# Order of work on three engines in the chunk loop of a hybrid decoder layer

**Profiler page.** How to read it: one execution, slowest core, us unless ns; L and a number is a source line. 1 busy time by engine, 2 the same in 40 slices (tenths; PEclk the granted TensorE clock), 3 DMA queues, 4 the chain that set the end, 5 groups by cost and what they waited for, 6 DMA issues and landing times. The chain is left out here.

```text
span 1364.4 us, 29707 instructions; the slowest of 8 cores (1360.4 to 1364.4 us)
## 1 busy us (share of the span) xinstructions
PE 1106.2 (81%) x7767; PEld 640.2 (47%) x7767; DVE 902.9 (66%) x1735; ACT 848.8 (62%) x1866; POOL 445.5 (33%) x935
## 2 busy tenths in 40 slices
PE   0243777878888888878888758999999999999997
PEld 0222445555555565556556433444444444445543
DVE  0123568877787877878877741894598389638862
ACT  1033677766777676677767641885588388737741
POOL 6004233243343333433342510861163055103310
PEclk9985799899999889999999979999999999989999
DMA  8982111112121211111211982991400230030002
GB/s 146 161 143 85 48 40 36 52 65 69 36 68 48 71 64 37 67 64 55 71 55 57 167 164 67 180 156 36 151 1 2 93 93 1 17 131 21 14 27 93
DMA packets 55880, 100.62 MB, mean 74 GB/s; under 512 B 8257, under 2 KB 35833, under 8 KB 55604
## 3 DMA queue, kind: packets, MB, share of 16 engines
q1 hardware_dynamic: 34788, 67.58, 15.4%
q0 software_dynamic: 20832, 30.07, 15.1%
q10 hardware_dynamic: 96, 1.08, 0.3%
HBM read 104.09 MB, written 25.76 MB: 95 GB/s over the span
## 5 line engine op out<-in xcount | busy, mean ns | idle before, releaser
L2176 PE MATMUL ps<-hnA,WA 128*128 128x512 bf16 x1408 | 311.8, 382 | 8.0 <-DVE hnA L1941 5.6
L1934 DVE SCALAR_TENSOR_TENSOR A<-R,vecB,A 128x512 f32<-128x512 f32 x352 | 243.3, 746 | 36.2 <-ACT A L2080 29.0
L2176 PEld LDWEIGHTS ps<-hnA,WA 128*128 128x128 bf16 x1408 | 136.7, 98 | 172.3 <-issue 14.2
L738 PE MATMUL ps<-hnA,WA 128*128 128x256 bf16 x1280 | 174.8, 283 | 32.1 <-ACT zy L1199 19.5
L1383 DVE SCALAR_TENSOR_TENSOR Acc<-Rst,vecA,Acc 128x256 f32<-128x256 f32 x384 | 164.4, 493 | 25.8 <-ACT Acc L1100 19.4
L2063 POOL COPY halo<-R 128x2 f32<-128x2 f32 x176 | 82.4, 468 | 286.3 <-ACT R L2079 280.9
L1989 PE MATMUL ps<-w_dn_sb,actT 128*128 128x512 bf16 x704 | 155.3, 379 | 1.6 <-DVE actT L1925 1.6
L738 PEld LDWEIGHTS ps<-hnA,WA 128*128 128x128 bf16 x1280 | 124.6, 101 | 65.6 <-issue 42.4
L1616 POOL COPY Rst<-halo 128x3 f32<-128x3 f32 x128 | 31.3, 246 | 340.8 <-DVE Acc L1383 325.3
L2079 ACT ACTIVATE R<-ps 128x512 f32<-128x512 f32 x176 | 105.2, 598 | 55.2 <-PE ps L2176 42.4
L2080 ACT ACTIVATE A<-ps,vecB 128x512 f32<-128x512 f32 x176 | 136.1, 774 | 0.0
(11 more groups left out here) (260 smaller groups left out, 2020.9 us busy)
## 6 DMA issues: line engine op xcount, KB each, us to landing
WA<-w_up POOLq DMA_DIRECT2D x10, 1024.0 KB, 19.4
xin<-x_p SPq DMA_DIRECT2D x16, 512.0 KB, 3.9
xres<-x_p SPq DMA_DIRECT2D x16, 512.0 KB, 4.7
x2s<-xres SPq DMA_DIRECT2D x16, 512.0 KB, 2.7
WA<-x2s SPq DMA_DIRECT2D x16, 512.0 KB, 4.7
y_p<-WA SPq DMA_DIRECT2D x16, 512.0 KB, 2.7
Hs<-st_ssm SPq DMA_DIRECT2D x48, 128.0 KB, 2.1
ssm_s<-Hs SPq DMA_DIRECT2D x48, 128.0 KB, 1.7
```

The costliest lines, as they stand in the source:

```text
L738: m = e.matmul(ps[:, bank, 0:T1], w_x_sb[:, kc, col:col + 128], hnT[t % 2][:, kc, :], start=kc == 0, stop=kc == 7)
L1934: e.scalar_tensor_tensor(At(half, fc), Rt(half, fc)[:, k:k + T2], fw(k, cc), At(half, fc), ALU.mult, ALU.add).then_inc(*up_dve.did(t, fc, ...
L2176: m = e.matmul(ps[:, 2 * half + fc % 2, :].rearrange("p (a b) -> p a b", a=2), w_up_of(kc, cc), hnA[:, :, kc, :], start=kc == 0, stop=kc == 7)
```

**Old kernel.**

| | us |
|---|---|
| median of 3 runs (lowest, highest) | 1367.4 (1365.5, 1368.4) |
| the profiled execution | 1365.9 |
| its span, slowest core (all cores) | 1364.4 (1360.4 to 1364.4) |
| busy in the span: TensorE, VectorE, ScalarE, GpSimd | 1106.2, 902.9, 848.8, 445.5 |

**Computes.**

```python
hn = rmsnorm(x, norm1_w)
z, xbc, dt_raw, v = jnp.split(hn @ w_in, ...)
xbc = silu(causal_dwconv(xbc, conv_buf, conv_w, conv_b))      # width 4
dt = softplus(dt_raw + dt_bias)
# chunks of 128 positions
decay = exp(where(causal, acum_l - acum_s, -inf))              # 128 x 128 per head
mix = cb * decay * dt
y_diag = einsum(mix, xs)
chunk_states = einsum(bm, exp(acum_end - acum) * dt, xs)       # "weighed" x
h = chunk_decay * h + chunk_states
y = (y_diag + einsum(cm, h_in, exp(acum)) + d_skip * xs) * silu(z)
y = rmsnorm(y per group of 384, ssd_norm_w)
x = x + concat([y, pooled means of v]) @ w_out
u = causal_dwconv(rmsnorm(x, norm2_w) @ w_up, ...)             # width 3
x = x + (silu(gate) * val) @ w_down
```

**Change tried.** Three places in the order of the mixer's loop. On GpSimd `weigh_x` in even slots, and `state_terms` for step 1 in all slots, go ahead of the first save and load, and `state_terms` for step 2 goes from round 4 to round 2. On ScalarE the exponential blocks 2 to 5 and the taps of groups 0 and 1 go ahead of the squares and the norms; `y_scale` goes behind block 4, and `sample_rstd` behind block 5. On VectorE `y_scale2` goes behind `y_off` of the third part, `mix` of block 3 and the first residual.

```diff
@@ ScalarE, slot c
                 end_scales(e, c)
+                decay_exp(e, c, 2)
+                group_tap(e, c, 0)
                 y_square(e, c - 1, 0)
                 y_square(e, c - 1, 1)
-                decay_exp(e, c, 2)
-                group_tap(e, c, 0)
+                decay_exp(e, c, 3)
                 hn_square(e, c + 4)
                 rstd(e, c)
+                group_tap(e, c, 1)
+                decay_exp(e, c, 4)
+                y_scale(e, c - 1, 1)
+                decay_exp(e, c, 5)
                 if c == NCH - 1:
                     sample_rstd(e)
-                decay_exp(e, c, 3)
-                y_scale(e, c - 1, 1)
-                group_tap(e, c, 1)
-                decay_exp(e, c, 4)
-                decay_exp(e, c, 5)
@@ VectorE, slot c
                 mix(e, c, 2)
-                y_scale2(e, c - 1)
                 y_off(e, c, 2)
                 mix(e, c, 3)
                 residual(e, c - 2, 0)
+                y_scale2(e, c - 1)
                 gated(e, c, 1)
@@ GpSimd, slot c
                 decay_state(e, c)
-                if j:
-                    weigh_x(e, c)
+                weigh_x(e, c)
+                state_terms(e, c, 1)
                 for i in range(10):
                     if i < ng:
                         history_save(e, n0 + i)
                         history_load(e, n0 + i + 4)
-                    if i == 0 and j == 0:
-                        weigh_x(e, c)
...
-                    if i == 1:
-                        state_terms(e, c, 1)
-                    elif i == 4:
+                    if i == 2:
                         state_terms(e, c, 2)
```

**Forecast.** No engine was full; TensorE, with the most work, stood still 13.7 us in a slot pair. Gains 20.4 + 14.0 + 6.5 + 2.0 + 7.0 = 49.9 us off 1365.9, plus 1.5 for the median, gave 1317.5, range 1298 to 1345.

**Effect.** Change in run time: -3.4%.

The changed kernel takes 1320.4 us (median of 4 runs, 1318.3 to 1321.0) against 1366.5 us: ratio 0.966, 95% interval 0.964 to 0.968. The prediction said 1317.5, in a range of 1298 to 1345. The profiled execution has a span of 1319.4 us, 45.0 less than before. In some executions the cores of one die run at a lower granted clock and the kernel takes some per cent longer; medians and ratios here are of the others alone.

What follows compares the result with a forecast made beforehand.

Steps and rivals of the forecast that it cites:

- Even slots: Slots 2 to 12, six: TensorE gets back 2.3 to 4.6 us each, taken as 3.4, in all 20.4 us.
- ScalarE: ScalarE's new order: norm up to 2.7 us later in odd slots, mostly covered by VectorE's later row scaling; counted as zero.
- Odd slots: Slots 3 to 11, five: TensorE gains 0.5 to 4.2 us each, taken as 2.8, in all 14.0 us.
- the first rival: Only TensorE's direct waits go, at the state matmul and in chunk 15: 31.3 us, giving 1336; chance 0.18.
- Before slot 2: A third of the 21 us of VectorE's waits lying before slot 2 is gained: 6.5 us, bounds 1 and 12.
- The last two chunks: Chunk 14 gains 2.0 us at mask block 2; the tail gains 7.0 as decay block 3 runs earlier in chunk 15.
- The cost on VectorE: In even slots the weighing meets mask block 2, near 5 us behind the decay's start; TensorE may lose 0.6 us.
- the second rival: GpSimd's burst blocks VectorE in full, losing 4.1 of 5.8 us in even slots: 22 us gained, 1345; chance 0.10.
- The slower rival: Row norm slips too late, VectorE waits at the row scaling in all 16 slots: 1378 at 6 us slip; chance 0.03.

Runs made afterwards that it cites:

- one head weighed: Changed kernel with GpSimd's weighing cut to one head of 24, the others left out: 1295.6 and 1297.8 us in two runs.
- that load in time: Changed kernel with the load of the samples' rows issued behind xin and xres in the last chunk's slot: 1314.9 us, ratio 0.963.

**Why the prediction was right, and where its steps missed.**

The mechanism is shown. GpSimd's part alone takes VectorE's wait for the product away and gives most of the gain, and the products' place alone gives all of what GpSimd's part gives. The time was 1320.4 for 1317.5, but single terms were further off and made up for each other, so that it came this close is in part luck.

- *Even slots*, 20.4 us forecast, 30.0 measured (39.8 to 34.8 us, six times); 5.0 each lies above my upper bound of 4.6. GpSimd's part gives 3.7 of it, near the 3.4 I took. The other 1.3 is VectorE's row scaling, which I had entered at zero under ScalarE as mere cover for the norm. I also didn't price the clock: TensorE was busy 34.4 us in slot 8 at 0.96 and 32.6 at 1.00. I had read slot 10, one of the two whose clock stayed at 1.00 behind the wait: it took 38.7 us and takes 34.8, a gain of 3.9, inside my bounds. The four whose clock fell took 39.9 to 41.5 and take 34.8 too.
- *Odd slots*, 14.0 us for five, measured 7.5 (slots 3 to 11 together, 213.8 to 206.3 us). One of the five, slot 11, took 2.7 us more than the others at a lower granted clock (0.93 over slots 10 and 11). The waits for the residual and the window mean went; the z gate's, 1.78 us, which I let go in part, is 2.0 us and stayed, and 0.9 us for ScalarE's taps came. VectorE's lead was not TensorE's: the first rival was half right here.
- *Before slot 2*, 6.5 us, measured -0.4. In slots 0 and 1 TensorE stood still 2.4 us less than before (18.0 for 20.4) and was busy 2.4 us more, at a granted clock of 0.91 for 0.93; in most of its variants these slots took 75.0 to 77.0 us, 1 to 3 less than before. My third of VectorE's 21 us had no row behind it. In slots up to 1 there is no chunk `c - 2`, hence no residual between the product and TensorE; TensorE waits for mask blocks there (8.6 us, 4.8 before), and with one head weighed these two slots are 5.7 us shorter.
- *The last two chunks*, 9.0 us, measured 5.6. Slot 14 gave 1.9 for 2.0 (32.6 to 30.7), but not as I said: block 2's mask did come ahead of the weighing, and the weighing then caught the product behind it (3.25 us for 0.68), so that TensorE's wait for block 3's mask, 2.54 us, is still 2.33; GpSimd's and ScalarE's parts without VectorE's leave the slot at 32.6. What gives the 1.9 is VectorE's row scaling out of the way, so this term was right by luck. TensorE in slot 14:

```profile
722.20 0.30 PE L817 MATMUL ps<-x_tok,EM 128*128 128x64 bf16 x4 [2.33 <-DVE EM L1365]
```

Behind it 3.7 for 7.0: block 3 ran at 746.5, 9 us ahead of the square, as said, and TensorE's 11.26 us became 5.86. But I didn't follow SyncE: the residual in front of the row scaling waited 6.3 us for its own load, which the square's wait of 8.43 us had covered before. With that load in time the stretch gains 12.5 us, near my upper ends (3.5 and 10).
- *The cost on VectorE* was as said for mask block 2 (4.7 us behind the decay's start, TensorE 0.63 us late), and VectorE did get in between GpSimd's instructions: the mask lost 2.0 us to the weighing, not the 4.1 of the second rival. That the weighing as a whole costs 0.9 to 1.4 us a slot, in odd slots already before the change, the prediction didn't ask.
- *ScalarE*: the norm's delay cost nothing where the row scaling stands behind the residual (no wait in odd slots), and a wait of about 1.1 us a slot where it doesn't. The slower rival, with its threshold at 5.3 us, did not come; but that ScalarE's and VectorE's parts alone are slower than no change I had nowhere.

**What to carry to other kernels.**

Look for a cheap operation that waits early in a queue and has urgent work behind it; moving the urgent work ahead took away here all 24.3 us of TensorE's wait for the residual, and the place of one engine's products was worth more than the reordering of two engines. Price an edit in the presence of the others: in slots 2 to 13 the same two reorderings cost 9 us while the old wait stood and were worth 9 when it was gone. Before counting a wait as gained in full, look at the queue that feeds the next one, down to the engine that only issues DMAs.

**What the runs showed of the hardware.**

*VectorE beside GpSimd.* Beside a 2.8 us weighing, VectorE's mask product took 2.38 us for 0.41, the sample step 2.96 for 0.82, six convolution passes 5.04 for 2.46, the row scaling (one tensor and a scalar per row) 3.02 for 1.06; products with one tensor in `ps` took 0.68 us with and without it. This agrees with the Trainium skill, "SBUF — State Buffer", section "Who interferes with whom", by which VectorE contends with a GpSimd instruction that reads SBUF when both its inputs are in SBUF or when it is in a mode that uses both ports, and the later of the two waits for the whole instruction of the other. In which mode the row scaling ran no row shows. I had used that for bf16 products alone, and expected the f32 convolution not to mind.

*TensorE's clock.* In the kernel before TensorE waited 2.93 to 3.22 us at the second pair of state matmuls in each even slot from 2 to 12. In four of the six the next 2.8 us were granted 0.50 to 0.62, where 0.50 is the level of 1.2 GHz; in slots 4 and 10 they were granted 1.00. Behind waits of 3.86 us, with ScalarE's and VectorE's parts alone, the next 3.4 us were granted 0.50 to 0.65 in all six, and eight matmuls took up to 3.62 us for 1.89. In the kernel before, even slots with the fall took 39.9 to 41.5 us and the other two 38.7 and 38.9: a fall cost 1.1 to 2.8 us on top of the wait. What decides whether it comes, these rows don't show.
